# Order of the gather, the gate rows and the block owners at the end of a mixture-of-experts router

## The diff under test

The first gather is issued before the two loads of the gate row and, in the second layer, the load of the final norm's gain. GpSimd no longer waits for the gain; VectorE waits for it at the final norm. The index is written before the owners of the extra blocks. The constant matmuls behind the logits are twenty instead of 26.

```diff
@@ out_proj_tensor
     logits_tensor(pe, k, m, TT - 1)
-    keep_clock(pe, k, 7, 26)
+    keep_clock(pe, k, 7, 20)
@@ router_vector
+    dve.wait_ge(m.tabled, 1)
+    dve.tensor_scalar(k.index, k.ps[:, 3, 0:2 * PAIRS], NOWHERE, None, ALU.add).then_inc(m.indexed, 1)
+
     ch.mark(dve.tensor_copy(k.meta[0:1, 1:1 + E], k.iota[0:1, 68:68 + E]))
...
     ch.link(dve.tensor_copy(k.meta[0:1, 1 + E:1 + MAX_BLOCKS], f("owner")[0:1, :]))
-
-    dve.wait_ge(m.tabled, 1)
-    dve.tensor_scalar(k.index, k.ps[:, 3, 0:2 * PAIRS], NOWHERE, None, ALU.add).then_inc(m.indexed, 1)
@@ moe_rows_gpsimd
     pool.wait_ge(m.indexed, 1)
     gather(k.index[:, 0:1])
+    gate_row_loads(pool, k, a, l, 5, k.gate_m, k.gate_m_b)
+    if l == 1:
+        gain = w["final_norm_g"].rearrange("(a d) -> a d", a=1).to_broadcast([P, D])
+        pool.dma_start(k.gain_2, gain).then_inc(a.gain_landed, 16)
     pool.wait_ge(a.gate_landed, 32 * 2)
     pool.tensor_tensor(k.gate_m, k.gate_m, k.gate_m_b, ALU.add).then_inc(a.gate_ready, 1)
@@ attention_gpsimd
     table_constants_gpsimd(pool, k, m)
-    gate_row_loads(pool, k, a, l, 5, k.gate_m, k.gate_m_b)
-    if l == 1:
-        gain = w["final_norm_g"].rearrange("(a d) -> a d", a=1).to_broadcast([P, D])
-        pool.dma_start(k.gain_2, gain).then_inc(a.gain_landed, 16)
-        pool.wait_ge(a.gain_landed, 16)
-    moe_rows_gpsimd(pool, k, m, a, t)
+    moe_rows_gpsimd(pool, k, w, m, a, t, l)
@@ second_part, VectorE
             placed_vector(dve, k, last, 1)
+            dve.wait_ge(a.gain_landed, 16)
             for tt in range(TT):
                 var_vector(dve, final, tt)
```

More of the change, by code:

```diff
@@ L2368, in moe_gpsimd, with moe_rows_gpsimd @@
     pool.memset(k.xg, 0.0).then_inc(m.xg_clear, 1)
-def moe_rows_gpsimd(pool, k, m, a, t):
+def moe_rows_gpsimd(pool, k, w, m, a, t, l):
     def gather(index):
```

## The program it belongs to

```python
def hierarchical_moe(h, w_group, b_group, w_expert, b_expert, w_gate, w_up, w_down):
    # best group of 4 -> best 2 of its 8 experts; weight = p_group * p_expert
    ...
    y = expert_dispatch(xf, expert_ids, weights, w_gate, w_up, w_down)

def expert_dispatch(xf, expert_ids, weights, w_gate, w_up, w_down):
    # tokens sorted by expert, each expert's segment padded to whole blocks
    ...
    def run_block(args):
        xb, e = args
        hid = jax.nn.silu(xb @ w_gate[e]) * (xb @ w_up[e])
        return hid @ w_down[e]
    ...

# in each layer i of second_block
x = x + g2 * y                  # g2: a row of 1,024 gates from the conditioning
# after the last layer
return rms_norm(x, final_norm_g)
```

## Baseline

| | before |
|---|---|
| median of 3 runs | 2445.83 us (2444.72 to 2456.11) |
| profiled execution, time / span | 2447.63 us / 2445.9 us |
| busy: PE / DVE / ACT / POOL | 90% / 31% / 18% / 11% |
| index table's matmuls, first layer | 1.99 us from 1069.84 us |
| owners, five VectorE operations, first layer | 0.17, 0.67, 0.67, 0.16, 0.17 us |
| weight table's 16 passes, first layer | 1.86 us from 1074.40 us |
| last constant passes before the transposes, first / second layer | 1.58 us from 1076.11 us / 1.58 us from 1944.54 us |
| gather's issue on GpSimd, first layer | 1.11 us from 1073.35 us |
| sum of the gate rows on GpSimd, first / second layer | 2.36 us from 1074.48 us / 2.38 us from 1943.67 us |
| share of DMA, 1070 to 1072 / 1076 to 1078 us | 1.02 / 0.07 |

### One profiled run, no edit

One profiled execution on the slowest core, in us unless ns is written; L12 is line 12 of the kernel. 1 busy time (PEld: TensorE's weight loads), 2 busy tenths in 40 slices (PEclk: granted clock), 3 DMA queues, 4 the chain that ended last, 5 costly groups with the idle time before them and its releaser, 6 DMA issues. The chain is left out here.

```text
span 2445.9 us, 24138 instructions
## 1 busy us (share of the span) xinstructions
PE 2209.7 (90%) x9430; PEld 1149.7 (47%) x9430; DVE 759.0 (31%) x1552; ACT 435.7 (18%) x817; POOL 262.3 (11%) x508
## 2 busy tenths in 40 slices
PE   8999999999999998998877777899899988888777
PEld 4354448888864445563322222344454733222222
DVE  2255625666432019241111111310472411000113
ACT  2222411000011017111000000110472211000001
POOL 3122102000000002111111100000131111111110
PEclk9999999999999999999999999999999999999999
DMA  7568826121231112179999999920003699999995
GB/s 267 181 206 275 289 84 243 69 104 69 81 138 69 69 38 101 44 304 420 407 427 428 421 417 421 346 72 0 35 1 138 236 417 416 427 428 427 427 422 238
DMA packets 128608, 586.91 MB, mean 240 GB/s; under 512 B 17960, under 2 KB 29616, under 8 KB 103436
## 3 DMA queue, kind: packets, MB, share of 16 engines
q1 hardware_dynamic: 113056, 548.72, 56.2%
q0 software_dynamic: 14864, 36.76, 4.1%
q10 hardware_dynamic: 604, 0.27, 0.1%
HBM read 571.31 MB, written 30.65 MB: 246 GB/s over the span
## 5 line engine op out<-in xcount | busy, mean ns | idle before, releaser
L2186 PE MATMUL ps<-ring,arena 128*64 128x512 f32 x1920 | 452.3, 612 | 95.7 <-ACT arena L2235 52.0
L2186 PEld LDWEIGHTS ps<-ring,arena 128*64 128x64 f32 x1920 | 142.8, 140 | 374.6 <-issue 281.2
L250 PE MATMUL ps<-hT,ring 128*128 128x512 f32 (+3 forms) x688 | 286.6, 578 | 4.2 <-issue 4.2
L2224 PE MATMUL ps<-ring,arena 128*64 128x512 f32 x960 | 239.9, 658 | 48.4 <-DMA ring<-in_expert_w_down 36.0
L250 PEld LDWEIGHTS ps<-hT,ring 128*128 128x128 f32 (+1 forms) x688 | 128.0, 190 | 161.0 <-issue 157.2
L257 PE MATMUL ps<-ring,hT 128*128 128x512 f32 x448 | 196.3, 597 | 0.1
L2264 DVE TENSOR_TENSOR arena<-ps,arena 128x512 f32<-128x512 f32 x32 | 22.1, 692 | 517.2 <-PE ps L2186 517.2
L2224 PEld LDWEIGHTS ps<-ring,arena 128*64 128x64 f32 x960 | 79.3, 151 | 188.3 <-issue 172.4
L1182 PE MATMUL ps<-hT,ring 128*128 128x256 f32 x640 | 141.6, 379 | 0.0
L257 PEld LDWEIGHTS ps<-ring,hT 128*128 128x128 f32 x448 | 85.2, 192 | 105.1 <-issue 104.5
L2269 DVE TENSOR_TENSOR arena<-ps,arena 128x1024 f32<-128x1024 f32 x30 | 36.7, 1225 | 310.4 <-PE ps L2224 310.4
(11 more groups left out here) (406 smaller groups left out, 2688.5 us busy)
## 6 DMA issues: line engine op xcount, KB each, us to landing
ring<-in_expert_w_gate SPq DMA_DIRECT2D x60, 2048.0 KB, 17.6
ring<-in_expert_w_up SPq DMA_DIRECT2D x58, 2048.0 KB, 17.1
ring<-in_expert_w_down SPq DMA_DIRECT2D x58, 2048.0 KB, 19.1
ring<-in_ada_w SPq DMA_DIRECT2D x24, 2048.0 KB, 11.1
ring<-in_diff_w_in SPq DMA_DIRECT2D x6, 2048.0 KB, 13.6
ring<-in_sb_w_in SPq DMA_DIRECT2D x6, 2048.0 KB, 20.0
ring<-in_ffn_w_gate SPq DMA_DIRECT2D x5, 2048.0 KB, 12.1
ring<-in_ffn_w_val SPq DMA_DIRECT2D x5, 2048.0 KB, 8.2
```

What stands on the lines that cost most here:

```text
L250: mm = pe.matmul(out, w[:, c, cols], x[:, c, :], start=(c == 0), stop=(c == chunks - 1))
L2186: mm = pe.matmul(k.ps[slots, 2 + kind, :], k.xT[:, c, slots], w[:, c, :], start=(c == 0), stop=(c == KD - 1))
L2224: mm = pe.matmul(k.ps[slots, 5 + half, :], k.hTt[:, c, slots], w[:, c, half * 512:(half + 1) * 512], start=(c == 0), stop=(c == KH - 1))
```

## Timing with the edit

New time over old: 1.0033, so close to no change.

The changed kernel takes 2455.19 us (median of 13 runs, 2452.01 to 2457.76); the kernel before took 2445.22 us beside it (13 runs). The ratio of the means is 1.0033 (that of the medians 1.0041), 95% interval 1.0022 to 1.0043: a third of a per cent slower.

The account below looks back on a forecast made before the run. The first expert product in each layer waits for a serial router chain, and shifts there reach the end about one to one. Delays in both layers sum to 2.7 to 6.4 us, say 4: 2449.5 us, between 2445 and 2455.

Parts of the forecast that it names:

- Direction and class: Whole kernel: 2449.5 us, between 2445 and 2455; within 0.5% 0.92, slower by over 0.5% 0.06, faster 0.02.
- The forecast's sum: Both layers' delays at the end of the router added: 2.7 to 6.4 us lost, say 4.
- Gate rows: Before VectorE's half of xT: loads issued after the gather land late, losing 2.5 to 4.4 us first layer, 0.2 to 2 second.
- The fear that they would take 20.8 us again: Gate loads land as slowly as before: starts 19 and 17 us later, time 2482 us; strongest way to end clearly slower.
- Constants: TensorE before the second layer's ranks: twelve fewer of 52 constant passes (8.68 us) give back 1.4 us.
- Owners: First layer, VectorE: index gains only 0.3 us; all behind the owners, weight table included, comes about 1.55 us later.

## Review

### Why the prediction was right in kind and short in size

**Main cause.** The first expert product waits for two things beside the gather, and the change made both late. The gate row is loaded only behind the gather, yet VectorE waits for its sum before its half of xT: that half starts 27.72 instead of 23.40 us after the logits in the first layer and 28.86 instead of 26.30 in the second. TensorE idles 3.79 and 5.08 us, its granted clock falls to 0.50, and the first product lasts 15.29 and 16.35 us instead of 13.95. From the sum of the logits to the first scaled hidden value the two layers together took 91.23 us instead of 80.82, 10.41 more; the medians differ by 9.97 us (2455.19 against 2445.22; ratio of the means 1.0033). Behind the gate row hides the second delay: the owners now stand between the index and the weight table, which starts 1.94 us later in the first layer. Put into the old kernel by themselves, the new order of gather and loads cost 14.22 us in the same stretches, and the index ahead of the owners 15.82 us (1.68 of them ahead of the edited place). Either alone cost more than both together: with the new order alone the transposes were early and TensorE stood idle for 5.99 and 7.36 us until the late gate row let VectorE go on, and with the index alone GpSimd's sum ran beside VectorE's delayed operations, one of which took 3.06 us in the first layer and one 3.10 us in the second instead of 0.16 and 0.17. With the wait for the gate row moved to its first use and the owners put back, nothing was lost: 78.79 us against 80.82, and 2442.06 us, 0.9972 of the kernel before.

**Direction and class: right.** A small loss within half a per cent was forecast. By the ratio, the time stated before (2445.83 us) becomes 2453.9 us, inside 2445 to 2455 but 4.4 us above the 2449.5 that was called likeliest; the median itself, 2455.19 us, lies 0.19 us above the range. The forecast's sum ends at 2452.2 us (2445.83 and 6.4). That the range reached the outcome is owed to room above the sum that none of its terms gives, and so in part to luck.

**Gate rows: right in the first layer, a little short in the second.** They were taken to land 4 to 6 us after a late issue, because DMA was quiet by then, and to cost 2.5 to 4.4 us in the first layer. The second load landed after 5.2 us, and the half of xT moved by 4.32 us. In the second layer 0.2 to 2 us were forecast and 2.56 came: the load took 6.5 us there, with the gain's load behind it in the queue; whether that is why was not tried. The fear that they would take 20.8 us again did not come true.

**Constants: right.** Twelve passes fewer were to give back 1.4 us in the second layer, where the ranks waited for them: the ranks started 6.56 instead of 8.29 us after the logits, 1.73 us. These are already in the 2.56 us, since the gate row's loads are issued behind the gather, and the gather waits for the ranks.

**Owners: the delay right, its price only half seen.** The weight table was to come 1.55 us later; it came 1.94 us later in the first layer, hidden behind the gate row. The forecast did not see that GpSimd's sum can hold VectorE's small operations, nor that the gap before the weight table may cost clock: with the gate rows alone put back ahead of the gather the kernel still took 2457.18 us. In the changed kernel's own trace neither cost much; the weight table took 1.97 us against 1.86.

**The step that failed: the sum.** "2.7 to 6.4 us lost, say 4" adds delays up to the start of the first product. Measured to that point they are 4.24 (first layer) and 2.47 (second), 6.71 us, just above the upper end. The term left out altogether is the product itself: 1.34 and 2.40 us, 3.74 together, from the clock that falls in the gap. With 14 constant matmuls put into the gap, the product took 13.95 us again in both layers, and 3.01 us came back. The trace of before showed what the half clock costs: 52 constant passes at the second layer's logits took 8.68 us, partly at the half clock, where the first layer's took 6.05 us at the full one. The forecast used that row for twelve passes, and did not ask what a new idle stretch would do to the work behind it. The row could not have told it, either: TensorE had been busy for 1.79 to 2.00 of every 2 us from 1908 us until the clock fell near 1920.

### What to carry to other kernels

When a load is moved behind something urgent, look for its first wait and not its first use: here the wait stood 24.87 us ahead of the use (second layer of the kernel before: VectorE's xT at 1948.00 us, the first result at 1972.87), and moving the wait, with the owners back in their place, made the later load free. A change on one engine has to be followed to the next meeting of all engines; where two parts each make a different input late, undoing one alone shows the other and looks like a refutation. And a gap on TensorE can cost more than its own length: here the slower clock of the work behind it added 3.74 us.

### What the runs showed of the hardware

GpSimd held VectorE. While GpSimd's sum of 128x1024 ran (in the kernel with the gate rows loaded ahead of the gather again, and in the one with the index alone moved), a VectorE tensor_scalar of 128x4 took 1.87 to 3.10 us instead of 0.17 and one of 1x16 3.06 us instead of 0.16; they ended within 0.04 us of the sum's end. Other small operations, such as a tensor_reduce of 128x4 (0.15 us), passed meanwhile. The Trainium skill, page "SBUF — State Buffer", section "SBUF: two separate sides", says that GpSimd and a VectorE operation in a two-port mode take a shared pair of ports as an exclusive lock, and that the one that comes second is blocked until the other ends. The traces agree in that the held operations ended with the sum; in which mode they ran no trace shows. The operations of 3.06 and 3.10 us were already held while the gather was being issued (1.11 and 1.10 us), before the sum began.

The same gap did not always cost clock: after 1.49 us of idle TensorE before the weight table the first layer's 16 passes took 1.97 us in the changed kernel's trace and 2.94 us with VectorE's wait moved to the first use. The Trainium skill, page "TensorE: Matmul & The Clock Gate", section "Part 1: The HAM clock gate", says that the clock goes to half when the engine idles and that activity brings it back; the longer gaps agree (3.79 and 5.08 us, then 0.50), and which short ones cost clock was not settled here. One fall came without a gap: in the kernel before the granted clock went from 1.00 to 0.50 near 1920 us, although TensorE had been busy for 1.79 to 2.00 of every 2 us since 1908, in the end with products of 36 columns (L1916).
